# Hybrid decoder trunk, two layers: three places of sums and norms moved in the order of work

**Trace summary.** How to read it: one execution, slowest core, us unless ns; L and a number is a source line. 1 busy time by engine, 2 the same in 40 slices (tenths; PEclk the granted TensorE clock), 3 DMA queues, 4 the chain that set the end, 5 groups by cost and what they waited for, 6 DMA issues and landing times. The chain is left out here.

```text
span 1342.2 us, 21812 instructions; the slowest of 8 cores (1331.2 to 1342.2 us)
## 1 busy us (share of the span) xinstructions
PE 1281.6 (95%) x8717; PEld 1216.0 (91%) x8717; DVE 593.1 (44%) x1396; ACT 438.6 (33%) x879; POOL 392.2 (29%) x485
## 2 busy tenths in 40 slices
PE   5999999999999989999999999999989979899999
PEld 3999998878999979999999999999989966699999
DVE  3546447556775552312232123321765565622122
ACT  6433324445655434121222212220344344410000
POOL 1222226534441755232442224330241323100000
PEclk8999999999999999999999999999999989899999
DMA  7121213300002723455544555200053151199920
GB/s 227 52 68 57 68 58 119 98 1 19 21 2 80 236 81 92 130 126 126 126 125 129 111 142 125 95 17 17 1 182 124 61 168 68 37 324 330 310 82 21
DMA packets 38388, 142.82 MB, mean 106 GB/s; under 512 B 4176, under 2 KB 9424, under 8 KB 37200
## 3 DMA queue, kind: packets, MB, share of 16 engines
q1 hardware_dynamic: 34960, 117.83, 27.5%
q10 hardware_dynamic: 3328, 23.59, 8.5%
HBM read 134.15 MB, written 24.26 MB: 118 GB/s over the span
## 5 line engine op out<-in xcount | busy, mean ns | idle before, releaser
L792 POOL TENSOR_TENSOR w_lo<-w_raw,w_hi 128x1024 fp32r<-128x1024 f32 x100 | 241.4, 2434 | 547.8 <-ACT w_hi L888 547.8
L1550 PE MATMUL ps<-g_hi,w_hi 128*128 128x322 f32 x832 | 260.5, 313 | 3.1 <-DVE g_lo L1368 2.1
L1550 PE MATMUL ps<-g_hi,w_lo 128*128 128x322 f32 x832 | 259.1, 311 | 0.0
L1550 PE MATMUL ps<-g_lo,w_hi 128*128 128x322 f32 x832 | 259.1, 311 | 0.0
L1550 PE MATMUL ps<-h_hi,w_hi 128*128 128x322 f32 (+1 forms) x528 | 173.6, 329 | 0.0
L888 ACT ACTIVATE w_hi<-w_raw 128x1024 fp32r<-128x1024 f32 x102 | 104.5, 1051 | 197.1 <-PE ps L1550 187.6
L1550 PE MATMUL ps<-h_lo,w_hi 128*128 128x322 f32 (+1 forms) x528 | 166.6, 315 | 0.0
L1550 PE MATMUL ps<-h_hi,w_lo 128*128 128x322 f32 (+1 forms) x528 | 166.3, 315 | 0.0
L1550 PEld LDWEIGHTS ps<-g_hi,w_hi 128*128 128x128 f32 x832 | 157.5, 189 | 3.9 <-issue 2.5
L1550 PEld LDWEIGHTS ps<-g_hi,w_lo 128*128 128x128 f32 x832 | 157.7, 190 | 0.3 <-issue 0.2
L1550 PEld LDWEIGHTS ps<-g_lo,w_hi 128*128 128x128 f32 x832 | 157.9, 190 | 0.0
(11 more groups left out here) (189 smaller groups left out, 2166.3 us busy)
## 6 DMA issues: line engine op xcount, KB each, us to landing
w_raw<-weights SPq DMA_DIRECT2D x120, 512.0 KB, 4.4
shifted_a<-cache_a ACTq DMA_DIRECT2D x8, 2044.0 KB, 16.2
w_whole_hi<-weights SPq DMA_DIRECT2D x28, 512.0 KB, 16.9
w_whole_lo<-weights SPq DMA_DIRECT2D x28, 512.0 KB, 17.5
x<-x SPq DMA_DIRECT2D x4, 1288.0 KB, 8.9
w_tail<-weights SPq DMA_DIRECT2D x8, 512.0 KB, 5.4
k_s_sb<-k_s SPq DMA_DIRECT2D x2, 1792.0 KB, 9.7
v_out<-stage ACTq DMA_DIRECT2D x10, 322.0 KB, 2.5
```

The lines of the kernel that those rows point to most:

```text
L792: nc.gpsimd.tensor_tensor(w_lo[slot][:], raws[raw_of(l, n)], w_hi[slot][:].bitcast(F32), ALU.subtract).then_inc(w_split[0], 1)
L1550: mm = pe.matmul(out, a[slot][:, at * P:(at + 1) * P], right[b], start=(first and i == 0), stop=(last and i == 2))
```

**Timings so far.**

- time, median of 3: 1366.46 us (1340.26 to 1367.28)
- profiled execution: time, span of the slowest core (core 1): 1343.97 us, 1342.2 us
- spans of the eight cores: 1331.2 to 1342.2 us
- busy share of the span: PE, DVE, ACT, POOL: 95%, 44%, 33%, 29%
- mean of a three-part matmul of 322 columns (records overlap): 311 to 313 ns
- granted clock of PE by slice: 0.8 in the first, 0.8 or 0.9 in four of the others, else full

**Reference program.**

```python
D_MODEL, DEPTH, HEAD_DIM, N_HEADS_A, N_HEADS_B, N_KV_B = 1024, 2, 64, 8, 8, 2
SEQ, DEC_BATCH, DEC_SEQ, D_FF = 1024, 8, 4, 2816

def rms_norm(x, g):
    return x * rsqrt(mean(x * x, axis=-1, keepdims=True) + EPS) * g

def mix_inputs(x, g_attn, w_in, qn_a, kn_a, qn_b, kn_b, pos):
    h = rms_norm(x, g_attn)
    qa, ka, va, qb, kb, vb = split(h @ w_in)          # by heads of 64 columns
    qa, ka = rope_partial(rms_norm(qa, qn_a), pos), rope_partial(rms_norm(ka, kn_a), pos)
    qb, kb = rope_partial(rms_norm(qb, qn_b), pos), rope_partial(rms_norm(kb, kn_b), pos)
    return qa, ka, va, qb, kb, vb

def mix_output_and_ffn(x, oa, ob, on_a, on_b, w_out, g_ffn, w_gate_up, w_down):
    oa = rms_norm(oa, on_a)                           # 512 columns of the dilated mixer
    ob = rms_norm(ob, on_b)                           # 512 columns of the window mixer
    x = x + concatenate([oa, ob]) @ w_out
    h = rms_norm(x, g_ffn)
    gate, up = split(h @ w_gate_up)
    return x + (silu(gate) * up) @ w_down

# for each of the two layers, for the prompt group and for the sample group:
#   q, k, v = mix_inputs(x, ...)
#   oa = dilated attention (three dilations, one softmax), ob = window attention with sinks
#   x = mix_output_and_ffn(x, oa, ob, ...)
```

**Change tried.** Three places change. In layer 0 `sum_out(1)` moves from before the first up product to behind it; that up product now waits for all but two of the output pieces to be added, since it writes to a bank of the output projection. In layer 1 `sum_heads(0)` moves behind the first piece of the third unit's projection, the third unit's second piece follows it, and the turning of the first value unit comes behind that piece. The normalisation of output rows is split by mixer: the dilated half's division, sum of squares, root and scaling are done one step earlier than the window half's, each half with its own logarithm, exponential and reciprocal, and a tile's turn waits for its own half alone.

```diff
@@ -555,11 +555,11 @@
         sink_added = Signal("sink_added", *NT)
         sink_exped = Signal("sink_exped", *NT)
         sums_done = Signal("sums_done", *NT)
-        inv_ready = Signal("inv_ready", *NT)
+        inv_ready = Signal("inv_ready", *[2 * n for n in NT])
         o_scaled = Signal("o_scaled", *[2 * n for n in NT])
         o_squares = Signal("o_squares", *[2 * (n + 1) for n in NT])
-        o_logged = Signal("o_logged", *[n + 1 for n in NT])
-        o_rooted = Signal("o_rooted", *[n + 1 for n in NT])
+        o_logged = Signal("o_logged", *[2 * (n + 1) for n in NT])
+        o_rooted = Signal("o_rooted", *[2 * (n + 1) for n in NT])
         o_normed = Signal("o_normed", *[2 * (n + 1) for n in NT])
         g_rounded = Signal("g_rounded", DC * (NT[0] + 1), 0)
         beside = Signal("beside", *[len(z.use) for z in plan])
@@ -1017,21 +1017,19 @@
                         nc.scalar.activation(pt[:, gr % 4, 0:(b - a) * R], turn_bank(gr)[:, 0:(b - a) * R], ACT.Copy
                                              ).then_inc(pt_ready[0].sem, 1)
 
-                def rms_rows(rows, n, e, scaled=None):
-
-                    for half in range(2):
-                        if scaled is not None:
-                            act.wait_ge(o_scaled.sem, o_scaled.at(l, scaled + half + 1))
-                        if half == 1:
-                            act.wait_ge(o_squares.sem, o_squares.at(l, 2 * e + 1))
-                        nc.scalar.activation(dump[0:n, :], rows[0:n, half * WA:(half + 1) * WA], ACT.Square,
-                                             accum_out=square_o[0:n, e, half:half + 1]).then_inc(o_squares.sem, 1)
-                    act.wait_ge(o_squares.sem, o_squares.at(l, 2 * e + 2))
-                    nc.scalar.activation(square_o[0:n, e, :], square_o[0:n, e, :], ACT.Ln, scale=1.0 / WA,
-                                         bias=eps[0:n, 0:1]).then_inc(o_logged.sem, 1)
-                    act.wait_ge(o_logged.sem, o_logged.at(l, e + 1))
-                    nc.scalar.activation(square_o[0:n, e, :], square_o[0:n, e, :], ACT.Exp, scale=-0.5
-                                         ).then_inc(o_rooted.sem, 1)
+                def rms_rows(rows, n, e, half, scaled=None):
+
+                    if scaled is not None:
+                        act.wait_ge(o_scaled.sem, o_scaled.at(l, scaled + half + 1))
+                    if half == 1:
+                        act.wait_ge(o_squares.sem, o_squares.at(l, 2 * e + 1))
+                    sums = square_o[0:n, e, half:half + 1]
+                    nc.scalar.activation(dump[0:n, :], rows[0:n, half * WA:(half + 1) * WA], ACT.Square, accum_out=sums
+                                         ).then_inc(o_squares.sem, 1)
+                    act.wait_ge(o_squares.sem, o_squares.at(l, 2 * e + half + 1))
+                    nc.scalar.activation(sums, sums, ACT.Ln, scale=1.0 / WA, bias=eps[0:n, 0:1]).then_inc(o_logged.sem, 1)
+                    act.wait_ge(o_logged.sem, o_logged.at(l, 2 * e + half + 1))
+                    nc.scalar.activation(sums, sums, ACT.Exp, scale=-0.5).then_inc(o_rooted.sem, 1)
 
                 def round_out(name, n, col, chunks):
                     act.wait_ge(beside.sem, beside.at(l, z.use[name] + 1))
@@ -1059,10 +1057,11 @@
                                              ).then_inc(s_exped.sem, 1)
                     if d == z.sample_at + 12:
                         act.wait_ge(beside_read.sem, beside_read.at(l, z.use["pick_b"] + 1))
-                        rms_rows(o_s, TS, ROW_NORMS[l].index("s"))
-                    if d >= 10 and d % 8 == 2 and d // 8 <= NT[l]:
+                        for half in range(2):
+                            rms_rows(o_s, TS, ROW_NORMS[l].index("s"), half)
+                    if d >= 9 and d % 8 in (1, 2) and d // 8 <= NT[l]:
                         ti = d // 8 - 1
-                        rms_rows(o_rows[ti % 2], R, ROW_NORMS[l].index(ti), 2 * ti)
+                        rms_rows(o_rows[ti % 2], R, ROW_NORMS[l].index(ti), d % 8 - 1, 2 * ti)
                     for name in z.turns_at.get(d, []) if l == 0 else []:
                         if name == "out":
                             round_out(name, TS, MAIN[l], range(DC))
@@ -1348,12 +1347,17 @@
                     at = (WA if m == "b" else 0) + p * P
                     nc.vector.tensor_copy(o_rows[ti % 2][0:R, at:at + P], ps[0:R, 5, 0:P]).then_inc(mix_kept.sem, 1)
 
-                def scale_rows(rows, n, e):
-                    dve.wait_ge(o_rooted.sem, o_rooted.at(l, e + 1))
-                    for half in range(2):
-                        part = rows[0:n, half * WA:(half + 1) * WA]
-                        nc.vector.tensor_scalar(part, part, square_o[0:n, e, half:half + 1], None, ALU.mult
-                                                ).then_inc(o_normed.sem, 1)
+                def scale_rows(rows, n, e, half):
+                    dve.wait_ge(o_rooted.sem, o_rooted.at(l, 2 * e + half + 1))
+                    part = rows[0:n, half * WA:(half + 1) * WA]
+                    nc.vector.tensor_scalar(part, part, square_o[0:n, e, half:half + 1], None, ALU.mult).then_inc(o_normed.sem, 1)
+
+                def divide_rows(ti, half):
+                    dve.wait_ge(inv_ready.sem, inv_ready.at(l, 2 * ti + half + 1))
+                    dve.wait_ge(mix_kept.sem, mix_kept.at(l, 8 * ti + 7 + half))
+                    rows = o_rows[ti % 2][0:R, half * WA:(half + 1) * WA].rearrange("p (h n) -> p h n", h=HA)
+                    nc.vector.tensor_tensor(rows, rows, inv_p[0:R, ti % 2, half * HA:(half + 1) * HA].unsqueeze(2).broadcast_to(
+                        [R, HA, HD]), ALU.mult).then_inc(o_scaled.sem, 1)
 
                 def rest_out(name, n, col, chunks, rounded):
                     if l == 1:
@@ -1380,7 +1384,7 @@
                         window_sums = sum_p[0:R, ti % 2, HA:]
                         nc.vector.tensor_tensor(window_sums, window_sums, sink_p[0:R, ti % 2, :], ALU.add).then_inc(sums_done.sem, 1)
                         dve.wait_ge(sums_done.sem, sums_done.at(l, ti + 1))
-                        nc.vector.reciprocal(inv_p[0:R, ti % 2, :], sum_p[0:R, ti % 2, :]).then_inc(inv_ready.sem, 1)
+                        nc.vector.reciprocal(inv_p[0:R, ti % 2, HA:], sum_p[0:R, ti % 2, HA:]).then_inc(inv_ready.sem, 1)
                     if 1 <= d <= z.count:
                         keep_mix(d - 1)
                     if d + 2 < z.count and len(z.keys[d + 2]) > 4:
@@ -1402,20 +1406,17 @@
                         dve.wait_ge(masked.sem, masked.at(l, z.chunk_at[8 * ti + 7, (len(z.keys[8 * ti + 7]) - 1) // 4, 1] + 1))
                         nc.vector.tensor_tensor(sink_p[0:R, ti % 2, :], min_p[0:R, ti % 2, HA:], params[0:R, l * NG + G_SINK:l * NG + G_SINK + HB],
                                                 ALU.add).then_inc(sink_added.sem, 1)
+                        dve.wait_ge(exped.sem, exped.at(l, 2 * (8 * ti + 7)))
+                        nc.vector.reciprocal(inv_p[0:R, ti % 2, 0:HA], sum_p[0:R, ti % 2, 0:HA]).then_inc(inv_ready.sem, 1)
+                        divide_rows(ti, 0)
                     if d >= 8 and d % 8 == 0 and d // 8 <= NT[l]:
+                        divide_rows(d // 8 - 1, 1)
+                    if d == z.sample_at + 13:
+                        for half in range(2):
+                            scale_rows(o_s, TS, ROW_NORMS[l].index("s"), half)
+                    if d >= 10 and d % 8 in (2, 3) and d // 8 <= NT[l]:
                         ti = d // 8 - 1
-
-                        dve.wait_ge(inv_ready.sem, inv_ready.at(l, ti + 1))
-                        dve.wait_ge(mix_kept.sem, mix_kept.at(l, 8 * (ti + 1)))
-                        for half in range(2):
-                            rows = o_rows[ti % 2][0:R, half * WA:(half + 1) * WA].rearrange("p (h n) -> p h n", h=HA)
-                            nc.vector.tensor_tensor(rows, rows, inv_p[0:R, ti % 2, half * HA:(half + 1) * HA].unsqueeze(2).broadcast_to(
-                                [R, HA, HD]), ALU.mult).then_inc(o_scaled.sem, 1)
-                    if d == z.sample_at + 13:
-                        scale_rows(o_s, TS, ROW_NORMS[l].index("s"))
-                    if d >= 11 and d % 8 == 3 and d // 8 <= NT[l]:
-                        ti = d // 8 - 1
-                        scale_rows(o_rows[ti % 2], R, ROW_NORMS[l].index(ti))
+                        scale_rows(o_rows[ti % 2], R, ROW_NORMS[l].index(ti), d % 8 - 2)
                     for name in z.turns_at.get(d, []):
                         if name == "near":
                             dve.wait_ge(sample_in.sem, sample_in.at(l, 96))
@@ -1653,16 +1654,18 @@
                 else:
                     for u, i in ((0, 0), (1, 0), (0, 1), (1, 1)):
                         project(u, i)
-                    sum_heads(0)
                 for u, (kind, k) in enumerate(UNITS):
                     if u < 2:
                         continue
```

(13 more changed lines are left out.)

**Effect.** Slower: a run takes 1.5% more time than it did.

| | before | after |
|---|---|---|
| time, median (lowest to highest) | 1366.68 us (1340.26 to 1459.41), 6 executions | 1364.24 us (1362.37 to 1366.65), 6 executions |
| profiled execution: time, span of the slowest core | 1343.97 us, 1342.2 us (core 1) | 1362.37 us, 1360.6 us (core 2) |
| spans of the eight cores | 1331.2 to 1342.2 us | 1328.8 to 1360.6 us |

The ratio of the two kernels was put at 1.0153, with a 95% interval of 1.0133 to 1.0172: slower by 1.5%, which is within 2%. This number can only be read with the granted clock of single pairs of cores beside it, since in some executions of either kernel a pair of neighbouring cores runs most of layer 1's last stage at 0.81 of full speed: the six executions of the changed kernel all had such a pair, and those of the kernel before that they are set against are the ones whose times (1340.26 and 1346.14 us) show none.

A forecast was written before the change was run, and what follows sets the result against it. TensorE, busy 95% of the span, was taken as the bound. Gains of 3.5 and 1.5, 1 and 2 us, less 1 us in other tiles, made 7 us off 1340.26 us: 1334 us predicted, between 1324 and 1361.

The forecast's parts named there:

- its base: Whole kernel: the 7 us sum was taken off 1340.26 us, the lowest time, nearly matched by the profiled execution.
- first part: Wait ahead of layer 0's second feed-forward sum: 3.5 us filled by the up product, 1.5 us from clock loss spared.
- a wait of about 2.4 us: Layer 0's second feed-forward sum: about 2.4 us of the 5.86 us wait stays, as it hangs on VectorE.
- second part: Layer 1's first head sum, wait 3.59 us: product starts 1.8 us earlier, part given back as new wait; counted 1 us.
- this way to end slower: Later head sum and split norms delay VectorE's and ScalarE's chains by more than TensorE gains; ends at 1346 us.
- third part: Last tile's turn, wait 4.31 us: one half's division, squares and scaling leave the chain, counted as 2 us.
- 1 us was allowed for all other tiles: Other tiles: more small instructions on ScalarE and VectorE may cost 1 us.
- The range: Whole kernel: 1324 to 1361 us, reaching that high because three times of the kernel before spread by 27 us.

**Why the prediction was wrong.**

**The measured slowdown of 1.5% is not the change's work; it is a low clock on a pair of cores that the kernel before shows as well.** In the changed kernel's profiled execution cores 2 and 3 ran layer 1's output and feed-forward stage at a granted clock of 0.81 for most of its length. From its 5310th product to the last, that stage took 188.2 and 189.3 us there and 161.3 us on each of the other six cores. When the unchanged kernel was run again, 11 of 12 executions had such a pair, and in the profiled one the four low cores took 188.3 to 188.6 us for the same stage. Counted over all executions with the cores listed, pairs at a low clock (a mean below 0.975 on one core of the pair) were 71 of 172 in the unchanged kernel and 11 of 48 in the changed one. So nothing shows that the change brings them. The step of the prediction that failed here is its base: it took its sum off 1340.26 us, the lowest of three times, an execution without such a pair, while most executions have one. What starts the 0.81 on one pair and not on another was not found; no run was made on it.

The Trainium skill, page "TensorE: Matmul & The Clock Gate", section "Seeing it yourself", tells of a peak-current limiter that takes a whole die of four cores to 13/16 of full speed, which is 0.81, once three of its cores run dense matmuls. The level agrees with the 0.81 measured here. The reach does not: cores 0 and 1, of the same die as cores 2 and 3, kept 1.00 in that stage, and the measurement decides.

With that set aside, the cores of the other pairs, at an undisturbed clock, measure the change itself. Their mean span was 1334.4 us unchanged (202 core spans) and 1335.6 us changed (74 core spans). The spans within a group scatter by 4 to 5 us, so a difference of two such means is good to about 1 us: the change as a whole cannot be told from nothing, where 7 us less was predicted. Its three parts, each by the mean spans of two kernels that differ in that part:

```
part                                    predicted   measured
sum behind the up product, layer 0        -5 us      -3.1 us  (1334.4 to 1331.3, this part alone)
head sum behind a piece of the third      -1 us      +3.5 us  (1332.1 with it put back, 1335.6 with it moved)
  unit, layer 1
rows normalised by halves                 -1 us      +0.8 us  (1331.3 to 1332.1; not told apart from nothing)
sum                                       -7 us      +1.2 us
```

**The first part was read rightly, but sized on one core.** The up product fills the wait ahead of the sum, and the wait and the low clock behind it go: in the changed kernel, and with this part alone, the stretch of 50 products around that sum takes 8.49 us on every core, at a clock of 1.00. Before, it took 17.4 us on core 1, on which the prediction was sized, and 8.9 to 12.8 us on the other seven, so the mean gain is 12.5 less 8.5, or 4.0 us, in that trace and 3.1 us over whole spans. The wait that it removes was 5.86 us on core 1, 2.4 us on six cores and 0.2 us on one. Here it is on core 0:

```profile
499.51 0.81 PE L1821 MATMUL ps<-squares_sum,ones 128*128 128x322 f32 x2 [2.45 <-DVE squares_sum L1495]
```

The prediction also said that a wait of about 2.4 us would be left, since the sum hangs on VectorE. In the changed kernel core 1 runs straight into the sum. The wait was left, with 2.37 us, on one of the 40 cores traced with this order, the only one on which an add of VectorE that the sum waits for took as long as on core 1 before (the last section shows both). The stretch took 12.75 us there, 4.6 us less than core 1's 17.4 us. So the 5 us counted fit the core that was read, and not the mean.

**The second part failed, and this step turned the sign.** The prediction counted a start 1.8 us earlier and took off a part for the later head sum. On core 1 the early start held: its wait fell from 3.59 to 1.82 us. But core 1 was again one of the longest. Over the eight cores of the kernel before, the wait ahead of the first head sum was 0.49 to 3.64 us, with a mean of 2.0 us, and in a second trace of it 1.1 us; in the changed kernel the wait for the third unit's low weights is 1.7 to 1.9 us on every core. So on the mean core hardly anything was to be gained. Core 2 before:

```profile
983.24 1.32 PE L1631 MATMUL ps<-t_buf,blocks 128*128 128x322 f32 x4 [0.49 <-DVE t_buf L1232]
```

What the later head sum costs was counted too low. On core 1 of the changed kernel VectorE's operand of the head sum was ready at 980.69 (979.80 and 0.89), and the sum itself came only at 986.63, behind 24 products that took 5.2 us at a mean clock of 0.67. ScalarE's logarithm waits for that sum, VectorE's key for ScalarE's root, and the copy of the first values comes later still:

```profile
987.92 0.80 ACT L993 ACTIVATE t_buf<-ps,eps 128x644 f32<-128x644 f32 x1 [10.07 <-PE ps L1632]
...
989.53 0.16 DVE L1277 TENSOR_TENSOR k_new<-t_buf 128x4 f32<-128x4 f32 x1 [5.46 <-ACT t_buf L996]
```

The next head sum then had to wait 2.2 us for VectorE on all 16 cores traced with the move, and 0.6 us on nearly all of the 40 without it. From the end of the four first pieces to that next head sum, core 1 needed 16.87 us with the move and 13.05 us with it undone. Of these 3.8 us the first wait is 0.7 (1.82 against 1.14), the second 1.6, and the slower 24 products 1.4. The low clock was left out of the price: the prediction named the 3.7 us at 0.54 behind the old wait, but no such stretch behind the new one, and in these first units the clock fell to 0.50 on 14 of 16 cores with the move and on 10 of 40 without it. The stretch of these units took 22.6 us with the move, as a mean over two traces, and 19.9 us in two traces of the unchanged kernel. The prediction had named this way to end slower, the chains of VectorE and ScalarE delayed by more than TensorE gains; for this part that is what happened.

**The third part gained where it was said to, and lost elsewhere.** At the last tile's turn TensorE's wait of 4.31 us became 1.72 and 0.52 us. The stretch of layer 1's attention with that turn took 90.0 to 90.8 us in the kernels without the split and 88.8 to 89.4 us in those with it (means of the cores), a gain of 1.3 us where 2 us were predicted. The loss is in layer 0's attention, which took 268.3 us without the split and 270.1 us with it (mean of all traced cores), where 1 us was allowed for all other tiles: there, between 316 and 331 us, the clock stays at 0.50 on some cores once the norms are split. The granted clock is the third number from the right in these windows of core 4, first in the changed kernel:

```profile
300.00:315.00 15.00, 13.87 (x88) 9.53 (x87) 7.59 (x21) 2.59 (x8) 4.11 (x12) 1.00 0.12 39
316.00:331.00 15.00, 14.16 (x59) 12.05 (x59) 8.17 (x29) 4.58 (x15) 2.25 (x8) 0.50 0.01 2
```

and in the kernel before:

```profile
300.00:315.00 15.00, 13.87 (x94) 10.12 (x92) 7.58 (x21) 3.40 (x11) 4.44 (x14) 1.00 0.13 40
316.00:331.00 15.00, 13.73 (x108) 12.23 (x108) 12.14 (x40) 9.65 (x31) 5.66 (x14) 1.00 0.01 2
```

In the 15 us ahead, TensorE is busy for the same 13.87 us in both; then the first gets 59 matmuls through and the second 108. The stretch of layer 0's attention took 274 us or more on 9 of 32 cores with the split, and on none of 24 without it, where most take 267 to 269 us. That the split brings this is likely from these counts, but the cause is open. The early division stands ahead of a copy that TensorE waits for and lengthens that pause from 0.8 to 1.3 us on cores at the full clock; with the division moved behind the copy the pause was 0.8 us again, and two of eight cores still took 274 us or more.

**The range** reached up to 1361 us, for the spread of the three times before (1340.26, 1366.46, 1367.28). The prediction set its sum against the lowest of them; 7 us off it is 1333.3 us, written as 1334. Two of the three, by their times, and 38 of the 43 executions that were measured later were of the other kind, with a pair of cores at a low clock, so the likeliest median of a kernel that the change leaves alone is near 1366 us and not 1340 us. Three times with a gap of 26 us and nothing between should have been read as two levels.

**What to carry to other kernels.**

Before a kernel's times are compared, list span and granted clock of every core: a pair of cores at 0.81 in one stage cost 27 us here, some twenty times what the change does to the other cores. Work moved ahead of a wait is free only while nothing hangs on the result that it pushes back; a sum that feeds ScalarE and VectorE, and through them the next unit, is to be run as soon as its operand is there, and the matmuls that were to fill the wait did less harm behind it here. When a wait is sized, read it on several cores, since the one with the longest span can be the exception: here the two waits of 5.86 and 3.59 us had means of 2.6 and 2.0 us over the eight cores.

**What the hardware showed unexpectedly.**

VectorE's add of squares, which takes 0.48 us by itself, took 9.78 us on core 1 of the kernel before, beside four subtractions that GpSimd ran back to back in 9.43 us. Timeline of that core:

```profile
487.81 9.78 DVE L1495 TENSOR_TENSOR squares_sum<-squares_sum,squares 128x322 f32<-128x322 f32 x1 [1.45 <-ACT squares L1097]
487.81 9.43 POOL L792 TENSOR_TENSOR w_lo<-w_raw,w_hi 128x1024 fp32r<-128x1024 f32 x4
...
498.71 0.48 DVE L1495 TENSOR_TENSOR squares_sum<-squares_sum,squares 128x322 f32<-128x322 f32 x1
```

On core 0 of the same execution the adds beside the same four subtractions took 2.82, 2.30 and 2.23 us, and the four subtractions 10.17 us: there VectorE came in between GpSimd's instructions. That is why core 1 waited 5.86 us for the sum and core 0 only 2.5 us. It happened on two of the 56 cores traced, the other one in the kernel with the head sum put back and the first half's division moved behind the copy:

```profile
494.57 9.86 DVE L1498 TENSOR_TENSOR squares_sum<-squares_sum,squares 128x322 f32<-128x322 f32 x1 [1.45 <-ACT squares L1096]
494.61 9.47 POOL L792 TENSOR_TENSOR w_lo<-w_raw,w_hi 128x1024 fp32r<-128x1024 f32 x4
...
506.09 0.81 PE L1824 MATMUL ps<-squares_sum,ones 128*128 128x322 f32 x2 [2.37 <-DVE squares_sum L1498]
```

On the other 54 these adds took 2.8 us at most. What decides between the two was not found: on core 0, too, the first add and the first subtraction started within 0.04 us of each other. The Trainium skill, page "SBUF — State Buffer", section "SBUF: two separate sides", says that a VectorE operation with two SBUF inputs and a GpSimd operation that reads SBUF exclude each other from a shared pair of ports for a whole instruction. The 2.2 to 2.8 us agree with that, beside subtractions of 2.4 us each, while the 9.78 us show VectorE kept out over four instructions in a row.
